# A bidirectional SSD and windowed-attention layer on eight cores: scores one slot earlier in the backward pass, transposes of x ahead of a projection, one transpose of B issued earlier

### What does this kernel compute?

```python
def hybrid_layer(x, ...):                     # x (4, 8192, 1024) f32
    proj = einsum('bsd,de->bse', rms_norm(x, norm_in_g), w_in)
    z, xbc, dt_raw, q, k, v, ga = split(proj, ...)
    xbc = silu(conv1d(xbc, width 5, depthwise) + conv_b)
    xs, Bm, Cm = split(xbc, ...)              # 16 heads of 64, 2 groups, state 128
    y = ssd(xs, dt_f, A_f, Bm, Cm) + reversed ssd(xs, dt_b, A_b, Bm, Cm) + d_skip * xs
    y_ssd = group rms_norm(y * silu(z))
    # attention: 16 heads, 4 kv heads, blocks of 128 queries see 384 keys
    logits = q k^T * scale + bias
    m = max(max(logits), sink)
    p = exp(logits - m)
    o = p v / (sum(p) + exp(sink - m))
    y_attn = rms_norm(o * silu(ga))
    return x + concat([y_ssd, y_attn]) @ w_out
out = rms_norm(hybrid_layer(...), final_norm_g)
```

### What does the change do?

In near steps (not in the 21-slot one) the twelve score blocks take slots 0 to 11 instead of 1 to 12, and the lists that hang on them (products with V, transposes of P, sums, stores) move one slot earlier. In slot 0 `dv_max` comes after the eviction of k. `pe_xT` is issued ahead of the slot's projection unit. In the 21-slot step the transpose of B for tile u = 1 is issued in slot 4 and waits only for the last reader of its buffer; the other one stays in slot 7.

```diff
--- before.py
+++ after.py
@@ -346,8 +346,7 @@
 
     def qslot(t, s):
 
-        r = s if t == NS else s - 1
-        return [16 * (t - NF - 1) + r] if att(t) and 0 <= r < (16 if t == NS else 12) else []
+        return [16 * (t - NF - 1) + s] if att(t) and s < (16 if t == NS else 12) else []
 
     def qconv(t):
 
@@ -362,27 +361,27 @@
         return out + [n * m + k for k, at in (last if t == NS else now).items() if at == s]
 
     def pvslot(t, s):
-        return listed(t, s, 8, {4: 0, 5: 1, 6: 4, 7: 5}, {0: 7, 1: 8, 2: 10, 3: 11},
+        return listed(t, s, 8, {4: 0, 5: 1, 6: 4, 7: 5}, {0: 6, 1: 7, 2: 9, 3: 10},
                       {0: 8, 1: 10, 2: 12, 3: 14, 4: 16, 5: 17, 6: 18, 7: 19})
 
     def ptslot(t, s):
-        return listed(t, s, 8, {6: 1, 7: 2}, {0: 4, 1: 6, 2: 8, 3: 10, 4: 12, 5: 13},
+        return listed(t, s, 8, {6: 1, 7: 2}, {0: 3, 1: 5, 2: 7, 3: 9, 4: 11, 5: 12},
                       {k: 3 + 2 * k for k in range(8)})
 
     def oslot(t, s):
-        return listed(t, s, 4, {2: 2, 3: 6}, {0: 9, 1: 12}, {0: 11, 1: 15, 2: 18, 3: 20})
+        return listed(t, s, 4, {2: 2, 3: 6}, {0: 8, 1: 11}, {0: 11, 1: 15, 2: 18, 3: 20})
 
     def snslot(t, s):
-        return listed(t, s, 4, {3: 0}, {0: 5, 1: 9, 2: 13}, {0: 5, 1: 9, 2: 13, 3: 16})
+        return listed(t, s, 4, {3: 0}, {0: 4, 1: 8, 2: 12}, {0: 5, 1: 9, 2: 13, 3: 16})
 
     def esslot(t, s):
-        return listed(t, s, 4, {2: 0, 3: 2}, {0: 6, 1: 10}, {0: 6, 1: 10, 2: 14, 3: 17})
+        return listed(t, s, 4, {2: 0, 3: 2}, {0: 5, 1: 9}, {0: 6, 1: 10, 2: 14, 3: 17})
 
     def dnslot(t, s):
-        return listed(t, s, 4, {2: 1, 3: 3}, {0: 8, 1: 11}, {0: 8, 1: 12, 2: 15, 3: 17})
+        return listed(t, s, 4, {2: 1, 3: 3}, {0: 7, 1: 10}, {0: 8, 1: 12, 2: 15, 3: 17})
 
     def stslot(t, s):
-        return listed(t, s, 2, {1: 7}, {0: 13}, {0: 16})
+        return listed(t, s, 2, {1: 7}, {0: 12}, {0: 16})
 
     def pslot(t, s):
 
@@ -483,10 +482,10 @@
         sp.wait_ge(s_wc[k % 6], k // 6 + 1)
         sp.dma_start(out=dst, in_=wst[kk % 4][:]).then_inc(s_ws[kk % 4], 16)
 
-    def sp_Bt(c):
-        for u in (1, 0):
+    def sp_Bt(c, us=(1, 0)):
+        for u in us:
             sp.wait_ge(*freed(c, "c4"))
-            sp.wait_ge(s_st, nst(c))
+            sp.wait_ge(s_st, nst(c - 1, 0) if us == (1,) else nst(c))
             sp.dma_start_transpose(out=Bt[u][:], in_=flat(xbcT[c % 2][:, u, 8:10, :])).then_inc(s_Bt[u], 16)
 
     def sp_xst(c):
@@ -559,8 +558,10 @@
                 if t == NS:
                     if s == 2:
                         sp_xst(NS - 1)
+                    if s == 4:
+                        sp_Bt(NS - 1, (1,))
                     if s == 7:
-                        sp_Bt(NS - 1)
+                        sp_Bt(NS - 1, (0,))
                     sp_early(10 + s)
             for k in wrange(t):
                 if k not in list(wrange(t))[:6]:
@@ -819,15 +820,14 @@
             for s in range(nslots(t)):
                 for q in qslot(t, s):
                     pe_qk(q)
+                for cc, s0 in owned(t):
+                    if s - s0 in (1, 4):
+                        pe_xT(cc, 1 if s - s0 == 1 else 0)
                 if s in pu:
                     pe_unit(t, pu[s])
                 for cc, s0 in owned(t):
-                    if 1 <= s - s0 <= 6:
-                        u = 1 if s - s0 <= 3 else 0
-                        if s - s0 in (1, 4):
-                            pe_xT(cc, u)
-                        else:
-                            pe_st(cc, u, (s - s0 - 2) % 3)
+                    if s - s0 in (2, 3, 5, 6):
+                        pe_st(cc, 1 if s - s0 <= 3 else 0, (s - s0 - 2) % 3)
                 if c == NF - 1:
                     if s in (1, 3):
                         pe_xTf(c, 1 if s == 1 else 0)
@@ -1291,7 +1291,8 @@
                 for H in oslot(t, s):
                     dv_o(H)
                 for q in qslot(t, s):
-                    dv_max(q)
+                    if s > 0:
+                        dv_max(q)
                 if t == NS and 17 <= s <= 20:
                     dv_zg(0, s - 17)
                 n = pu.get(s, "")
@@ -1305,6 +1306,9 @@
                     dv_v(t, int(n[1]))
                 elif n == "dt":
                     dv_dtsum(t)
+                if s == 0:
+                    for q in qslot(t, s):
+                        dv_max(q)
                 if s == 11 and t < NF:
                     dv_dec(t)
             for q in qconv(t):
```

### What does the profiler show before the change?

The page is one execution under the profiler, slowest core; times in us unless marked ns, Lnnn a source line. Parts: engine busy times, 40 slices in busy tenths (PEclk is TensorE's granted clock), DMA queues, the critical chain, the costliest instruction groups (busy, mean ns, idle before and its releaser), DMA issues.

```text
span 1692.3 us, 53273 instructions; the slowest of 8 cores (1682.0 to 1692.3 us)
## 1 busy us (share of the span) xinstructions
PE 1472.5 (87%) x15728; PEld 1006.2 (59%) x15728; DVE 1220.6 (72%) x2959; ACT 1166.9 (69%) x2634; POOL 663.7 (39%) x839
## 2 busy tenths in 40 slices
PE   0588888898899999989989966899999999999995
PEld 0477767677777777777777743444444444444442
DVE  2567665448877787877877865787888888888873
ACT  4566666548887888888887763566666766666663
POOL 2001010002222222222222222577777777777774
PEclk9899999999999999999999977999999999999997
DMA  8799996248998899999998789876766766677663
GB/s 231 210 212 261 281 270 173 60 96 163 195 205 183 202 192 196 208 185 204 194 200 172 159 224 215 220 171 162 184 179 189 178 163 179 180 189 176 168 163 93
DMA packets 488916, 316.62 MB, mean 187 GB/s; under 512 B 417696, under 2 KB 424192, under 8 KB 487936
## 3 DMA queue, kind: packets, MB, share of 16 engines
q1 hardware_dynamic: 488640, 313.22, 79.4%
HBM read 139.60 MB, written 72.88 MB: 126 GB/s over the span
## 4 chain that ended last, share of the span: by engine, by line
PE 52%; issue 13%; DVE 11%; ACT 10%; DMA 7%; SPq 4%; POOL 1%; DVEq 1%; ACTq 0%; POOLq 0%
PE PJ L587 16%; PE PJ L1587 10%; PE PJ L1605 6%; PE QP L749 4%; PE QP L1646 3%; SPq L471 3%; DMA xf<-x 3%; DMA pT<-P 3%; DVE Lt L1795 3%; ACT P L933 2%; PE PX L655 2%; PE QP L1633 2%; PE PX L771 2%; DMA stg<-w_in 1%; DVE CBm L1785 1%
## 5 line engine op out<-in xcount | busy, mean ns | idle before, releaser
L587 PE MATMUL PJ<-hT,w_sb 128*128 128x256 bf16 x4128 | 495.9, 275 | 21.8 <-ACT xpad L900 9.8
L587 PEld LDWEIGHTS PJ<-hT,w_sb 128*128 128x128 bf16 x4128 | 399.4, 98 | 87.1 <-issue 30.0
L1183 DVE CUSTOM_DVE_ANT_0 LG<-QP,biasQ_sb,nsk 128x384 f32<-128x384 f32 (+1 forms) x512 | 288.9, 609 | 91.7 <-PE QP L749 76.1
L933 ACT ACTIVATE P<-LG,nm 128x384 bf16<-128x384 f32 (+1 forms) x512 | 306.1, 599 | 68.7 <-DVE nm L1183 48.0
L1605 PE MATMUL PJ<-wo,catT 128*128 128x512 bf16 x1024 | 244.4, 382 | 4.4 <-DMA catT<-catbf 4.4
L1587 PE MATMUL PJ<-wzg,hTc 128*128 128x512 bf16 x1024 | 245.4, 383 | 0.0
L1795 DVE SCALAR_TENSOR_TENSOR Lt<-QP,CBm 128x512 bf16<-128x512 f32 x256 | 175.8, 687 | 60.9 <-ACT QP L1706 51.2
L1605 PEld LDWEIGHTS PJ<-wo,catT 128*128 128x128 bf16 x1024 | 98.8, 98 | 117.2 <-issue 9.1
L1587 PEld LDWEIGHTS PJ<-wzg,hTc 128*128 128x128 bf16 x1024 | 98.1, 98 | 115.1 <-issue 9.8
L1706 ACT ACTIVATE QP<-QP 128x512 f32<-128x512 f32 x256 | 148.8, 582 | 18.9 <-PE QP L1646 18.9
L749 PE MATMUL QP<-KTz,QT 128*128 128x384 bf16 (+2 forms) x672 | 126.2, 297 | 38.1 <-ACT xbcT L920 31.5
(11 more groups left out here) (164 smaller groups left out, 2982.8 us busy)
## 6 DMA issues: line engine op xcount, KB each, us to landing
xf<-x SPq DMA_DIRECT2D x64, 512.0 KB, 5.6
xr<-x SPq DMA_DIRECT2D x32, 512.0 KB, 4.8
out<-fin SPq DMA_DIRECT2D x32, 512.0 KB, 3.3
os<-ob SPq DMA_DIRECT2D x31, 512.0 KB, 3.7
oc<-os SPq DMA_DIRECT2D x31, 512.0 KB, 5.3
stg<-w_in SPq DMA_DIRECT2D x24, 512.0 KB, 6.4
xbcs<-xbcT SPq DMA_DIRECT2D x32, 384.0 KB, 5.9
xbc<-xbcs SPq DMA_DIRECT2D x32, 384.0 KB, 4.2
```

The source lines that it names most:

```text
L587: m = pe.matmul(out[:, c * 256:(c + 1) * 256].rearrange("p (a b) -> p a b", a=2), w_sb[:, kc, col + c * 128:col + (c + 1) * 128], hT[t % 3 ...
L933: ac.activation(P4[g % 3][:, (q % 2) * 2 + par, c0:384], LG[q % 4][:, par, c0:384], AF.Exp, scale=-1.0, bias=nm[m % 2][:, h:h + 1], accum_ ...
L1183: dv.tensor_tensor_reduce(out=LG[q % 4][:, par, c0:384], in0=QK[2 * (q % 2) + par][:, c0:384], in1=biasQ[:, h, c0:384], scale=-1.0, scalar ...
```

### What were the times without the change?

| | |
|---|---|
| time, median of 3 | 1697.11 us (1695.36 to 1701.87) |
| profiled execution | 1693.4 us, span of its slowest core 1692.3 us |
| granted TensorE clock, mean by core | 0.967 to 0.970 |
| TensorE matmul busy | 1472.5 us, 87% |
| VectorE busy | 1220.6 us, 72% |
| ScalarE busy | 1166.9 us, 69% |
| chain that ended last | PE 52%, issue 13%, DVE 11%, ACT 10%, DMA 7% |

### What did the forecast say?

TensorE was taken to set the pace in the near steps, its idle time being what can be won. Net 0.5 us a step over 15 steps (8 us) plus 4 us for B: 1697 - 8 - 4 = 1685 us, range 1672 to 1697.

### What happened to the run time?

Run time went up by 1.4%.

| | before | after |
|---|---|---|
| time, median | 1696.8 us (4 runs) | 1720.6 us (4 runs, 1720.2 to 1723.0) |
| ratio, 95% interval | | 1.0144 (1.0127 to 1.0161) |
| span of the profiled execution | 1692.3 us (core 7) | 1719.1 us (core 0) |
| TensorE matmul busy | 1472.5 us | 1463.7 us |
| granted TensorE clock, mean by core | 0.967 to 0.970 | 0.972 to 0.979 |

The account below looks back on a forecast made before the run.

Parts of the forecast that it names:

- The step at the table load: End of a near step: scores come before q3's eviction, Silu's table loads 1.2 us sooner, ScalarE catches up about 1.1 us.
- The later scaling of x: Start of a near step: extra maxima bring the state matmul 0.9 us later, a loss of about 0.6 us.
- The step that failed first: Start of a near step: x's transposes come earlier, but VectorE's order holds the scaling; no size given.
- The transposed B: 21-slot step: TensorE stands 8.7 us for B; issued three slots earlier, about half is won, 4 us.
- The way to a slower kernel that was named: Near steps: ScalarE cannot catch up, scaling costs 0.9 us in 15 steps, B wins nothing: 1710 us; slower by over 0.5%: 0.07.

### Why was the prediction wrong?

It forecast 1685 us, and the change took 1720.6. **The main cause: two pieces of work were moved in TensorE's order in front of results that VectorE had not made yet, and each move costs some 16 to 21 us over 14 steps, while the shift of the scores gives only 7 to 8.** The clock granted to TensorE was not lower than before (0.972 to 0.979 against 0.967 to 0.970). A near step is a list of 13 slots, walked by each engine in its own order; 14 of them took, on core 4 and as the median of the eight cores:

| kernel | core 4, us | against before | median of 8, us | against before |
|---|---|---|---|---|
| before | 579.7 | | 580.3 | |
| all of the change | 606.3 | +26.6 | 607.2 | +26.9 |
| change, transposes of x behind the projection again | 589.9 | +10.2 | 593.6 | +13.3 |
| change, products with V, output, store and transposes of P in their old slots | 588.2 | +8.5 | 588.4 | +8.1 |
| both put back: scores, maxima and sink sums early | 572.4 | -7.3 | 572.3 | -8.0 |
| before with the transposes of x ahead alone | 602.8 | +23.1 | 602.0 | +21.7 |

The transposes of x cost 15.8 us on core 4 (588.2 - 572.4) and 16.1 by the medians, the lists (products with V, transposes of P, output and store) 17.5 (589.9 - 572.4) and 21.3. With the gain of the scores that makes 26.0 of the 26.6 us on core 4; by the medians it makes 29.4, more than the 26.9 measured, so the two costs overlap by some 2.5 us. The kernel with only the transpose of B moved, whose near steps are those of the kernel before, took 580.0 us (median of 8) in a run on another chip, so that chip and run do not make these differences.

- **The step at the table load: right.** The wait of 2.1 us for the first Silu was to shrink to about 0.9 us, as ScalarE would do its last exponentials ahead of the eviction of the last projection (q3) and load Silu's table 1.2 us sooner. The table loads 0.6 us after that eviction began instead of 1.8. The wait measured 0.9 to 1.1 us, and with the scores alone early 13.5 us in 15 steps instead of 31.5. The load itself is 1.28 us in the trace. The Trainium skill, page "ScalarE activation tables: per-element evaluation and per-set limits", section "What a function is on this engine", gives 1283 ns between functions of two sets, and the trace agrees.
- **The later scaling of x: right in kind and nearly in size.** One more pair of maxima ahead of it was to bring the state matmul 0.9 us later, a loss of 0.6 us a step; the wait grew from 11.5 to 22.3 us in 14 or 15 steps, 0.7 us each. Net 0.5 us a step was forecast for the scores, 8 us in all; the scores alone gave 7 to 8 us. The whole kernel with only them and the earlier B took 1685.1 us, 12.7 less than the kernel before beside it. That this is the number forecast is partly luck: the forecast has 4 us for B, which gave nothing, and some 4 to 5 us of the gain were found in no stage.
- **The step that failed first: "the transposes of x come earlier, but VectorE's order, not they, holds the scaling".** In the changed kernel that sentence holds: with the transposes back in their place the wait for the scaled x stayed at 21.2 us. (In the kernel before it holds in part: the transposes moved alone cut that wait from 11.5 to 8.2 us.) But by it the move was put at no gain and also at no cost, and it was not asked what the second group of transposes in a step waits for. It writes a bank that VectorE's second addition to the state still has to read, and that addition comes in the same slot. Behind a projection of 1.75 us the wait was hidden: before, the addition ended 0.6 us ahead of the transposes. In front of the projection TensorE stands 1.1 us, then the projection comes late and VectorE stands 1.6 us for it. Put into the kernel before, alone, this move made it 1.18% slower, 1717.8 us; with the rest of the change kept and only this put back, the kernel took 1710.8 us instead of 1720.6.
- **The step that was left out: the lists.** The sum has no term for the products with V moving with the scores. The list of products has two parts: what belongs to a tile's first slots was moved, and what it still has to finish of the tile before was not. The first product with V moved to slot 6 while the output that frees its bank stayed in slot 6, so the slot of distance between them was gone: 11.2 us of waits in 14 steps. With products, output, store and transposes of P put back the kernel took 1703.3 us. All of these together cost 17.5 to 21.3 us in the near steps; the transposes of P alone, moved in the 1685.1 us kernel, cost 2.7 to 4 of them, and the wait for the output is 9 to 12. The rest is not assigned.
- **The transposed B: wrong.** Half of an 8.7 us stall in the last, 21-slot step was counted, 4 us. Alone this move gave nothing (ratio 0.9996, 0.9975 to 1.0017; the step took 52.4 us against 52.3, medians of the cores), though the stall fell to 2.4 us: the waits for transposes of P rose from 4.1 to 8.9 us. The chain of waits in that step runs through the queue that issues the DMAs, in the kernel before too, where it was there already while TensorE stood the 8.7 us; a transfer that only changes its place in the queue doesn't shorten it.
- The way to a slower kernel that was named, some 1710 us, rested on ScalarE not catching up, which did not happen, and on a loss of 0.9 us a step at the scaling of x, which was 0.7. Its third part, that the earlier B wins nothing, came true. Neither of the two costs above was in it.

In the 1.11 us for which the transposes waited, TensorE started no matmul of the projection behind them, though it had nothing else to do; in the kernel before, where the projection stood in front, it ran in that time. The projection's weight loads began at 722.20 us, while the transposes (721.81 us, 0.61 long) were in flight. The Trainium skill, page "TensorE: Matmul & The Clock Gate", section "Architectural detail: the array is 16× 32×32, not 1× 128×128", says that TensorE's queue can pull weight loads ahead of matmuls in flight; the trace agrees with that, and shows no matmul pulled ahead.

### What carries over to other kernels?

Before an operation is moved earlier in an in-order engine, ask for each instance of it in the loop what its own waits are, those that free its buffer above all, and what it now stands in front of; one instance that is free to go says nothing of the next. When a schedule is shifted by a slot, shift or check also the part that ends the work of the step before: distances between a bank's reader and its next writer are otherwise silently lost. And a long wait in a stretch that a DMA queue sets is no term for a sum until the chain of waits passes through it.

### What did the runs show that was not expected?

A wait of 1.1 us in front of a projection costs more than itself. Moving the transposes alone gave a new wait of 15.5 us in 14 steps, but the near steps grew by 23.1 us and TensorE had another 4.5 us of idle issue time at the same instructions; the remaining 3 us, and the 3.3 us by which the wait for the scaled x fell, were not traced. The costs of the two bad moves add up on core 4 to within 1 us (26.0 of 26.6), but that core is no fair sample: by the medians of the eight cores (29.4 of 26.9) and by whole-kernel ratios putting back both gave more (1.0144 to 0.9923) than the two alone together (to 1.0077 and to 1.0023). With the products early and the transposes of x in place, the cores' spans ran from 1688.3 to 1708.8 us, while those of the kernel before lay between 1682.0 and 1692.3: the metric is the slowest core, and part of the spread lies in the near steps (588.8 to 597.6 us). On the three cores with the longest near steps TensorE's projections waited 7.0 to 7.9 us for ScalarE to evict an earlier one (xpad, 410 to 985 us), on the three with the shortest 3.4 to 3.7 us. Why ScalarE is later on some cores stays open.
